# A decoder step of attention over prompt and samples: compression in parts, scores ahead of keys, gates earlier, first loads in halves

### What is the reference?

```python
ada = silu(c) @ w_ada + b_ada                  # 9 vectors -> shift, scale, gate
h = rmsnorm(x, norm_w) * (1 + scale) + shift
u, zp, q, zn, kvc, kvs, kvw, gl = split(h @ w_in)
pool = pool_mix(history, u)                    # trailing means over 2, 4, 8, 16 less u, a linear map per group
comp = gelu(blocks(kvc, 32, stride 16) @ phi_w1 + bias) @ phi_w2     # per K or V, group
o_c = softmax(q @ comp_k) @ comp_v             # compressed branch; its sums choose blocks of 64
o_s = attention over 16 chosen blocks (samples), over all 8 blocks (prompt)
o_w = attention over the last 512 rows
nsa = g0 * o_c + g1 * o_s + g2 * o_w
y = rmsnorm(x + gate * (concat(rmsnorm(pool) * silu(zp), rmsnorm(nsa) * silu(zn)) @ w_out))
```

### What was edited?

1. The first gather is issued in two halves of each row (on its own semaphore each), and phi_w1 in sixteen loads, those for the first four steps ahead; steps 0 to 3 need first halves only.
2. The adaLN blocks come before steps 10, 11, 15, 16, 18 and 19, `turn_ada` in three parts before steps 21, 22 and 23.
3. The prompt's compression is spread: one pair of xp is transposed before each of jobs 11 to 18 (banks 4 and 5) and multiplied before the next job (banks 6 and 7); ACT alone makes its copies; jobs below 21 use four banks (`job_bank`). xp is loaded right behind the store of cmp_new.
4. The prompt's second layer and u's last transposes stand before job 30. The first cmp unit's scores come ahead of the keys' transposes, and the key copies (`KT` order) lie among the first units on ACT and DVE. The copy of u's last rows goes to ACT, pcomp_v's zeros on POOL to an earlier place.
5. In each group's first head pair t goes down, in its second up.
6. The gate's transposes and spreading matmuls stand in `gate_slot`, one in each chunk of the last sequence, with DVE copies between; the attention half of tile 0 is squared, scaled and mixed on ACT and DVE ahead of the end of that sequence.

```diff
...
-        job_bank = [j % 8 if j < CMP_JOB else (j - CMP_JOB) % 6 for j in range(len(jobs))]
+        XP_AT = CMP_JOB - 2 - JP
+        assert XP_AT >= first_job[1]
+        job_bank = [j % 4 if j < CMP_JOB else (j - CMP_JOB) % 6 for j in range(len(jobs))]
...
-        ADA_AT = {JP + 5: 2, JP + 6: 3, JP + 7: 4, 2 * JP: 5}
-        ADA_TURN = 2 * JP + 2
+        ADA_AT = {JP + 2: 0, JP + 3: 1, JP + 7: 2, 2 * JP: 3, 2 * JP + 2: 4, 2 * JP + 3: 5}
+        ADA_TURN = 2 * JP + 5
...
+        KT = [(0, 2), (G, 3), (2, 4), (4, 5), (1, 6), (5, 7)]
+        assert G == 3 and len(KT) == 2 * G
         MH = H // 2
         units = []
         for g in range(G):
             units.append(("cmp", g, None, None, None))
             for m in range(g * R // 2, (g + 1) * R // 2):
-                for t in range(NT):
+                for k in range(NT):
+                    t = k if m % (R // 2) else NT - 1 - k
                     for s in range(2):
                         units.append(("full", g, m, t, s))
...
+            halves = quad_i[:, 0, 0:2]
+            for half in range(2):
+                own_step.done(pool.tensor_scalar(halves[:, half:half + 1], stride_f[:, 0:1], 2.0, float(half), ALU.mult, ALU.add))
+            for half in range(2):
+                pool.indirect_dma_start(
+                    out=caches[0][:, half * ST // 2:(half + 1) * ST // 2].rearrange("p j c -> p (j c)"), out_offset=None,
+                    in_=half_rows, in_offset=bass.IndirectOffsetOnAxis(ap=halves[:, half:half + 1], axis=0),
+                ).then_inc((cache_in[0], half_in)[half], 16)
             pool.wait_ge(cache_in[0], 16)
+            pool.wait_ge(half_in, 16)
             gather_cache(1)
...
+            pool.wait_ge(x_turned, 2 * (NT + 1))
+            pool.memset(pcomp_v[:], 0.0).then_inc(pcomp_v_zero, 1)
             pool.wait_ge(job_done, block_jobs[-1])
-            pool.memset(pcomp_v[:], 0.0).then_inc(pcomp_v_zero, 1)
...
+            for part in range(2):
+                for m in range(2):
+                    some = slice(m * JP + part * JP // 2, m * JP + (part + 1) * JP // 2)
+                    for j in range(2):
+                        for k in range(2):
+                            sp.dma_start(w1[j * d:(j + 1) * d, some, k, :], w1_rows[j, k][:, some]).then_inc(phi_in[part], 16)
...
-                if n - n_ada == 3:
                     sp.wait_ge(cmp_stored, 16)
                     sp.dma_start(xp[:].rearrange("p j c -> p (j c)"),
                                  new_cmp_p[0, 0].rearrange("(s j) k g d -> s (j k g d)", j=ST)).then_inc(xp_in, 16)
...
-            def turn_ada():
...
+                for c in range(part * KC, (part + 1) * KC):
                     m = G * d + c * NB
                     last = pe.matmul(ps[:, 7, m:m + NB], ada_rows[:, c * P:(c + 1) * P], sel_ada[:], start=True, stop=True)
-                last.then_inc(ada_turned, 1)
+                if part == 2:
+                    last.then_inc(ada_turned, 1)
...
+                if n == JP // 2:
+                    pe.wait_ge(half_in, 16)
...
+                    pe.wait_ge(phi_in[s // (JP // 2)], 16 * 8)
...
-            for n in range(2):
-                ada_block(n)
             pe.wait_ge(pe_bias_made, 1)
             pe.wait_ge(hist_out, 1)
             for n in range(JP, NSTEP):
                 b, s = divmod(n, JP)
                 if n in ADA_AT:
                     ada_block(ADA_AT[n])
-                if n == ADA_TURN:
-                    turn_ada()
+                if ADA_TURN <= n < ADA_TURN + 3:
+                    turn_ada(n - ADA_TURN)
                 turn_step(n)
...
+            def compressed_prompt():
+
...
+                last.then_inc(pcomp_sum, 1)
+                k = CMP_JOB + 5
+                assert job_bank[k] == 5
+                pe.wait_ge(job_out[by[k][0]], by[k][1])
+                for m in range(PW // P):
+                    pe.transpose(ps[0:HIST, 5, m * P:(m + 1) * P], uT[:, m, T - HIST:], ident[:])
+                    last = pe.transpose(ps[0:NS, 5, PW + m * P:PW + (m + 1) * P], uS[:, m, :], ident[:])
+                last.then_inc(u_last_turned, 1)
+
             compressed_steps = {1: lambda: compressed_scores(0), 2: lambda: compressed_scores(1), 5: compressed_groups,
-                                7: lambda: compressed_turn(1), 9: compressed_values}
...
+            def turn_prompt_rows(s):
+
+                if s == 0:
+                    pe.wait_ge(xp_in, 16)
+                for j in range(2):
+                    if s >= 1:
+                        pe.wait_ge(xp_out[j], s)
+                    for c in range(KV // P):
+                        last = pe.transpose(ps[:, 4 + j, c * PSTR:(c + 1) * PSTR], xp[:, 2 * s + j, c * P:(c + 1) * P],
+                                            ident[0:PSTR, 0:PSTR])
+                    last.then_inc(xp_turned, 1)
+
...
+                for k in range(2):
+                    for m in range(2):
+                        last = pe.matmul(ps[:, 6 + k, 0:G * PC].rearrange("p (g n) -> p g n", g=G),
+                                         w1[:, m * JP + c, k, :], xpt[:, c, k * G:(k + 1) * G, m:m + PC],
+                                         start=(c == 0 and m == 0), stop=(c == JP - 1 and m == 1))
+                if c == JP - 1:
+                    last.then_inc(hid_p_sum, 1)
...
-                if j == xp_job:
-                    compress_prompt()
+                if XP_AT < j <= XP_AT + JP:
+                    sum_prompt_rows(j - XP_AT - 1)
+                if XP_AT <= j < XP_AT + JP:
+                    turn_prompt_rows(j - XP_AT)
...
-                    for k in range(CMP_JOB - 8, CMP_JOB):
...
-            for e in range(2):
-                pe.wait_ge(job_out[e], count[e])
...
-                    last = pe.transpose(ps[0:d, n, t * P:(t + 1) * P], kv[:, t, s * KV + g * d:s * KV + (g + 1) * d], ident[:])
...
+            assert units[0][0] == "cmp" and job_bank[CMP_JOB + 6:CMP_JOB + 10] == [0, 1, 2, 3] and len(jobs) == CMP_JOB + 10
+            pe.wait_ge(job_out[0], count[0])
+            pe.wait_ge(job_out[1], by[CMP_JOB + 7][1])
+            pe.wait_ge(pcomp_made, 1)
+            score(0)
+            pe.wait_ge(job_out[1], count[1])
+            for x, bank in KT:
+                s, g = divmod(x, G)
+                if bank == 5:
+                    pe.wait_ge(u_last_out, 1)
+                if bank == 6:
+                    pe.wait_ge(comp_out, 1)
+                for t in range(NT):
+                    last = pe.transpose(ps[0:d, bank, t * P:(t + 1) * P], kv[:, t, s * KV + g * d:s * KV + (g + 1) * d], ident[:])
+                last.then_inc(kt_turned, 1)
+
             for n in range(NU + 4):
-                if n < NU:
+                if n == 1:
+                    for e in range(2):
+                        pe.wait_ge(kt_made[e], 1)
+                if 1 <= n <= 3:
+                    pe.wait_ge(kt_made[0], n)
+                if n == 3:
+                    pe.wait_ge(kt_made[1], 3)
+                if 1 <= n < NU:
                     score(n)
...
+            def gate_slot(c):
+
+                if c == 0:
+                    pe.wait_ge(z_out, NZ)
+                else:
+                    pe.wait_ge(gate_copied, c)
+                if c < 2:
+                    for k in range(4):
+                        last = pe.transpose(ps[0:NB, 6, k * P:(k + 1) * P], ada_t[:, 2 * KC + 4 * c + k, :], ident[:])
+                    last.then_inc(gate_turned, 1)
+                elif c < 4:
+                    pe.matmul(ps[:, 6, :], sel_prompt[:], gate_bc[:, (c - 2) * 512:(c - 1) * 512], start=True, stop=True)\
+                      .then_inc(gate_spread, 1)
+                else:
+                    for n in range(2):
+                        last = pe.matmul(ps[n * NS:(n + 1) * NS, 6, :], sel_seq[:], gate_bc[:, n * 512:(n + 1) * 512],
+                                         start=True, stop=True)
+                    last.then_inc(gate_spread, 1)
...
+                    if b == DB - 1:
+                        gate_slot(c)
...
-                    spread_gates()
...
+                if e == 0 and XP_AT <= j < XP_AT + JP:
+                    copy_prompt_pairs(eng, j - XP_AT)
+                if e == 0 and j == XP_AT + JP:
+                    eng.wait_ge(hid_p_sum, 1)
+                    for k in range(2):
+                        eng.activation(hid_p[:, k].rearrange("p g n -> p (g n)"), ps[:, 6 + k, 0:G * PC],
+                                       ACT.Gelu_apprx_tanh, bias=pe_bias[:, k:k + 1]).then_inc(hid_p_made, 1)
                 if j - CMP_JOB in steps:
...
                 slot = xpt[:, s].rearrange("p (c h) n -> p c h n", h=2)
-                copy(slot[j * d:(j + 1) * d, :, 0, :], bank[0:d])
-                copy(slot[j * d:(j + 1) * d, :, 1, :], bank[d:P]).then_inc(xp_out[j], 1)
+                eng.copy(slot[j * d:(j + 1) * d, :, 0, :], bank[0:d])
```

(38 more changed lines are left out.)

187 lines of the change are left out of this document (64 added, 123 removed).

### What does the profiler show before the change?

How to read it: one execution, slowest core, us unless ns; L and a number is a source line. 1 busy time by engine, 2 the same in 40 slices (tenths; PEclk the granted TensorE clock), 3 DMA queues, 4 the chain that set the end, 5 groups by cost and what they waited for, 6 DMA issues and landing times.

```text
span 825.3 us, 15322 instructions
## 1 busy us (share of the span) xinstructions
PE 747.2 (91%) x6221; PEld 546.4 (66%) x6221; DVE 420.1 (51%) x935; ACT 292.4 (35%) x775; POOL 110.2 (13%) x178
## 2 busy tenths in 40 slices
PE   0889899999989997999969989899999999969995
PEld 0847699999975776965555566666676767654441
DVE  0736468888871245003256566566544444442443
ACT  0326344444450001100036556564333333661411
POOL 2300250000000000000058411112012111000000
PEclk9999999999998999599988999999999999978998
DMA  9995923333000305020055820001276767321121
GB/s 244 339 354 208 400 97 153 153 154 153 2 0 1 95 11 155 1 84 1 1 188 234 334 75 2 2 2 27 97 246 231 243 218 245 151 108 53 51 87 41
DMA packets 37529, 108.09 MB, mean 131 GB/s; under 512 B 5715, under 2 KB 21122, under 8 KB 36307
## 3 DMA queue, kind: packets, MB, share of 16 engines
q1 hardware_dynamic: 31699, 56.77, 20.6%
q0 software_dynamic: 5760, 50.33, 16.4%
HBM read 101.80 MB, written 11.55 MB: 137 GB/s over the span
## 4 chain that ended last, share of the span: by engine, by line
PE 78%; DVE 7%; DMA 5%; SPq 3%; ACT 3%; issue 2%; POOL 1%; ACTq 0%; DVEq 0%; POOLq 0%
PE ps L901 13%; PE ps L1068 8%; PE ps L1066 8%; PE ps L1381 7%; PE ps L1217 5%; DMA wcols<-in_w_ada 5%; PE ps L878 4%; PE ps L1122 3%; PE ps L1171 3%; PE ps L1298 3%; PE ps L1282 2%; PE ps L1146 2%; PE ps L1230 2%; SPq L674 2%; PE ps L1035 2%
## 5 line engine op out<-in xcount | busy, mean ns | idle before, releaser
L901 PE MATMUL ps<-xd,w 128*128 128x192 f32 (+1 forms) x512 | 93.2, 325 | 0.0
L901 PEld LDWEIGHTS ps<-xd,w 128*128 128x128 f32 x512 | 85.0, 191 | 0.0
L878 PE MATMUL ps<-ident,cache 128*128 128x128 f32 x384 | 54.9, 281 | 19.9 <-DMA w<-in_phi_w 18.9
L1068 PE MATMUL ps<-wcols,hT 128*128 128x384 f32 (+1 forms) x192 | 68.2, 516 | 2.2 <-issue 2.2
L1217 PE MATMUL ps<-zw,hT 128*128 128x256 f32 x256 | 63.5, 388 | 3.1 <-ACT z_gate L1620 2.2
L878 PEld LDWEIGHTS ps<-ident,cache 128*128 128x128 f32 x384 | 46.8, 146 | 25.7 <-issue 23.2
L1066 PE MATMUL ps<-hT,wcols 128*128 128x288 f32 x256 | 63.4, 411 | 0.0
L1396 ACT COPY xt<-ps 64x384 f32<-64x384 f32 x64 | 30.2, 472 | 86.4 <-PE ps L878 86.1
L1066 PEld LDWEIGHTS ps<-hT,wcols 128*128 128x128 f32 x256 | 49.2, 193 | 13.8 <-issue 0.3
L1068 PEld LDWEIGHTS ps<-wcols,hT 128*128 128x128 f32 x192 | 37.6, 198 | 30.0 <-issue 15.2
L1925 DVE TENSOR_REDUCE peak<-ps 128x2 f32<-128x256 f32 (+3 forms) x48 | 39.5, 822 | 34.1 <-PE ps L1125 33.9
(11 more groups left out here) (321 smaller groups left out, 1202.9 us busy)
## 6 DMA issues: line engine op xcount, KB each, us to landing
wcols<-in_w_ada SPq DMA_DIRECT2D x6, 2048.0 KB, 10.5
win_rows<-in_state_win_kv SPq DMA_DIRECT2D x8, 768.0 KB
out<-in_state_win_kv SPq DMA_DIRECT2D x1, 6048.0 KB
zw<-in_w_in SPq DMA_DIRECT2D x4, 1024.0 KB, 6.4
wcols<-in_w_in SPq DMA_DIRECT2D x2, 1536.0 KB, 10.9
w_o<-in_w_out SPq DMA_DIRECT2D x1, 3072.0 KB, 11.6
w<-in_phi_w SPq DMA_DIRECT2D x4, 512.0 KB, 9.0
x_rows<-in_x_prompt SPq DMA_DIRECT2D x1, 2048.0 KB, 16.3
```

The source lines that it names most:

```text
L878: last = pe.transpose(ps[:, (2 * n + j) % 3, c * P:(c + 1) * P], caches[b % 2][:, 2 * s + j, c * P:(c + 1) * P], ident[:])
L901: last = pe.matmul(out, w[:, k, :], x[:, k * G:(k + 1) * G, 0:width], start=(s == 0 and k == 0), stop=(s == JP - 1), skip_group_check=True)
L1068: last = pe.matmul(ps[:, job_bank[j], 0:width], hT[:, c, t * P:(t + 1) * P], w[:, c, col:col + width], **flags)
```

### What were the times without the change?

| | |
|---|---|
| median of 3 runs | 827.3 us (826.16 to 833.15) |
| the profiled execution | 827.02 us, of it 825.3 the profiled span |
| PE busy | 747.2 us (91%) |
| DVE, ACT, POOL busy | 420.1, 292.4, 110.2 us |
| bytes moved | 108.09 MB |

### What did the forecast say?

PE was taken as the bound, busy 91% of 825.3 us, so edits pay by removing its idle or half-clock stretches. Terms -3.5 - 12.2 - 2.4 + 0 - 2.0 = -20.1 from 827.0 gave 807 us, range 797 to 818.

### Faster or slower?

The kernel now needs 2.2% less time.

The changed kernel takes 810.31 us, the median of 4 runs (808.99 to 811.63); the kernel before took 828.15 in its 4. The ratio is 0.978, 95% interval 0.975 to 0.980: 2.2% faster. The profiled execution takes 809.79 against 827.02, a span of 808.0 against 825.3, so the trace has 17.3 us to account for; 20.1 were forecast.

The account below looks back on a forecast made before the run.

Parts of the forecast that it names:

- (a): Start and cache phase: first gather in halves and adaLN blocks later, -3.5 us, bounds -10 and +2.
- (c): Jobs: prompt compression spread among them at full clock, -12.2 us, bounds -10.8 to -13.6.
- (d): Between jobs and attention: compressed scores ahead of keys, POOL's chain released earlier, -2.4 us, bounds 0 and -7.
- (e): Attention groups: new unit order, shorter waits set against light units' loss, 0 us net, bounds -4 to +5.
- (f): Last sequence: gate spread there instead of before the projection, -2.0 us, bounds -5 and +3.
- the term for the spread work: Jobs: 64 compression matmuls at full clock take 7.0 us, 48 small transposes 3.9 us.
- The collision: Cache phase: gather 3 and adaLN loads 4 and 5 share full queues, block 5 waits, +5.2 us (0 to 8).
- Cutting `turn_ada` into three parts among steps takes away a stretch at half clock: Cache phase: the slow step behind L852 takes 4.10 us, the next 2.59, so -1.5 us.
- the loss of the four light units: Middle of a group: four t = 0 units together give PE little work, loss taken as equal to the shrinking waits.
- L1381 starting some 24 us earlier: Sign at the projection: L1381 was to start some 24 us earlier than 750.
- the loss of the early start: Rival, chance 0.13: first half lands at 18.5, start and cache phase about +2, light units cost 3: 814 to 816 us.
- The slower case: Rival, chance 0.02: light units idle PE in attention, half of each of two groups at half clock: 850 us.

Follow-up runs that it names:

- hold_gather: Changed kernel, with POOL issuing the gather of sequence 3 only once adaLN block 5's weights have landed: 807.33 us, ratio 0.973.
- first_halves_alone: Kernel before with only the first gather and phi_w1 in halves, adaLN blocks at their old places: 830.4 us, ratio 1.002.
- both_gates_back: Changed kernel with gather 3 behind block 5's weights, the samples' gathers among head additions, and part 6 undone: 801.38 us, ratio 0.966.
- rows_later: Changed kernel with POOL's eight sample gathers issued one behind each head addition from the fifth on: 806.74 us, ratio 0.973.
- scores_first_alone: Kernel before with only part 4, cmp scores ahead of keys and key copies among the first units: 827.96 us, ratio 0.999.
- order_back: Changed kernel with t upwards in all head pairs, as before the change: 816.99 us, ratio 0.985.
- both: Changed kernel with gather 3 held behind block 5's weights and the samples' eight gathers among the head additions: 796.25 us, ratio 0.962.

### Why was the prediction right?

The time fell into the range, and the compression was by far the largest part, as forecast; of 20.1 us 17.3 came in the profiled execution. That the sum came so close is partly luck: (a), (c) and (d) brought 5.3 us less than forecast, and 1.7 were lost where no loss was foreseen, while (e) and (f) brought 3.4 more, and 0.7 came ahead of job 5, where traces with and without the change spread over 36.1 to 37.7 us. The order of the smaller parts by size came out otherwise. Part by part:

**(c)** carried the result, as forecast: -10.8 from job 5 on, -12.2 forecast. The wait and the half clock went, and the new wait at job 21 came, 0.79 for 0.85; xp was there in time. Mis-sized was the term for the spread work: 8 x 1.53 = 12.2 us instead of 7.0 + 3.9 = 10.9.

**(a)** brought -1.3, not -3.5. The start gained 8.7 (6.8), and two experiments show the mechanism given for it; steps 0 to 7 gave 0.7 back, the first products taking longer at full clock. The wait for hist_out is 2.14 (1.9), the waits of 3.8 went. The collision came where and as long as said, 5.38 for 5.2, though at block 4 rather than 5, and hold_gather shows that gather 3 is its cause; the slow work behind it costs 1.9 (1.5). Two steps failed. "Cutting `turn_ada` into three parts among steps takes away a stretch at half clock" gained nothing: the step behind the first part takes 3.98, where the one behind L852 took 4.10. The 0.85 wait for comp_k, which the prediction only moved, now stands right ahead of `turn_ada`; that it is the cause isn't shown, as the clock fell at L852 with no wait ahead, and in both it didn't fall behind the same wait. And the step behind the wait for hist_out ran slow, which the sum put at nothing: from the start of step 8 to block 0, 55.80 - 50.45 = 5.35, where the same work took 65.54 - 61.38 = 4.16 before. In sum -8.7 + 0.7 + 2.1 + 1.2 - 3.8 + 5.4 + 1.9 = -1.2. That the later blocks alone cost 8 us and the halves alone gain nothing wasn't foreseen; the prediction added terms that hold only together. And its "what is queued behind on SP isn't wanted before sequence 0 is through" missed hist_rows, wanted right behind it: PE waited for it in first_halves_alone, hold_gather and both_gates_back.

**(d)** is right in its mechanism, too large in its size. POOL's first addition moved from -12.8 (job 21) to -14.6, so -1.8 for -2.4, and rows_later shows POOL's chain to be the gate. But the second group moved only from -12.8 to -13.5, so PE gained 0.7 (1.0 in scores_first_alone): the half clock behind the longer wait cost the 1.05 shown above, and the sum has no such term, though the prediction named this wait as one that slow work would follow.

**(e)**: 0 forecast, -2.0 in the trace and -2.3 by order_back. The waits at the group ends shrank, and the loss of the four light units that was set against them doesn't show.

**(f)**: -2.0 forecast, -3.3 in this execution, about -1 over all, which is within the spread. The step that the slow stretch "ends later relative to the work, and the projection's first matmuls run in it" held in some executions (67.0 to 67.1 for the projection in order_back and both) and not in others (65.88 here). The sign "L1381 starting some 24 us earlier" doesn't follow from the prediction's own sum, which gives 21.6; it was 17.2.

Of the rivals, the loss of the early start came nearest: most of it did go, to the hist wait, the half clock and the collision. The slower case didn't occur: no half clock came from the light units. A loss of 1.7 at the first z gate work was in no case; it isn't put down to the change, as traces with and without it show both lengths (last section).

The Trainium skill (TensorE: Matmul & The Clock Gate, Part 1: The HAM clock gate) says that the point at which the clock changes varies from run to run. The traces here vary more than that: whether a stretch falls to half clock at all differs between executions (last section). The prediction gave such a range only to the stretch behind the collision, and took the others as sure or absent.

### What carries over to other kernels?

A transfer that starts earlier can hold up what is loading beside it, as gather 3 did here (15.7 us for the two loads, 8.7 without it): list, for each full stretch of the queues, the due times of all that is in flight, and hold back the one with slack (here one wait on POOL was worth about 7 us of the cache phase). An engine off the critical path can be the gate through the order of its own program: moving eight gathers behind the first additions gained 7.8 us in its place, the scores moved ahead about 1. Where executions differ by several us, compare marks with equal code around them, not medians.
